# Two-model stack: the scan mixer's chunk tables multiplied in the layout in which they are stored

## The chip, the cores and the metric

The kernel runs on one core of a Trainium2 chip. A core has five engines with instruction queues of their own: TensorE (PE in the profile), VectorE (DVE), ScalarE (ACT), GpSimd (POOL) and SyncE (SP), which here only issues DMAs. The metric is the device time of one execution in microseconds (us).

## What is computed

A stack of two models on 512 positions of 1024 channels in float32. The first model has four layers, each a mixer and a gated feed-forward block: Fourier mixer, scan mixer (S5), dilated attention, Fourier mixer. The second is one layer of four parallel mixers. The change lies in tables of the scan mixer, which are made while the first feed-forward block runs. Cut to that:

```python
def swiglu(h, w_gate_up, w_down):
    gate, up = jnp.split(h @ w_gate_up, 2, axis=-1)
    return (jax.nn.silu(gate) * up) @ w_down

def _s5_direction(u, lam_re, lam_im, log_dt, b_re, b_im, c_re, c_im, reverse):
    ...
    lam_bar = jnp.exp(lam * dt)
    b_bar = ((lam_bar - 1.0) / lam)[..., None] * lax.complex(b_re.astype(f32), b_im.astype(f32))
    bu = lax.complex(jnp.einsum('bsgp,gnp->bsgn', u, b_bar.real),
                     jnp.einsum('bsgp,gnp->bsgn', u, b_bar.imag))
    a = jnp.broadcast_to(lam_bar, bu.shape)
    ...
    _, hs = lax.associative_scan(combine, (a, bu), axis=1, reverse=reverse)
    c = lax.complex(c_re.astype(f32), c_im.astype(f32))
    return jnp.einsum('gpn,bsgn->bsgp', c, hs).real
```

There are 64 groups of 16 channels, each with 64 complex states, in two directions. The kernel steps the scan over chunks of eight positions. For that it needs, for each group, eight powers of lam_bar times b_bar (into the chunk), times c (out of it), and their products (within it).

## The kernel before

Each engine runs a program written out by hand. Every float32 matmul is three: weights and activations are split into a rounded part and a remainder (wh_ and wl_, hh_ and hl_, ah_ and al_). A unit of weights is 128x2048: SyncE loads it into raw_ three units ahead, ScalarE casts it to wh_ two units ahead, VectorE subtracts to get wl_ (the remainder).

**The feed-forward block** (`ffn_tensor`, `ffn_scalar`, `ffn_vector`, `ffn_sync`) works in two halves of the hidden width. A half has eleven gate blocks j = 0 to 10: TensorE multiplies eight tiles for the gate and eight for the up part into two PSUM banks out of four, so block j+2 takes the banks of block j. VectorE scales the gate bank ("ga(j)", htf_ from ps and rs_, which frees that bank), ScalarE applies silu, VectorE multiplies with the up bank and scales, ScalarE writes ah_ and VectorE al_ ("al(j)"). Then the down projection multiplies eight outputs, m = 0 to 7, over all eleven blocks; output 0 comes to block 10's ah_ and al_ last. VectorE adds each to x_.

**The tables** are made by background generators beside it: `prep_sync`, `prep_scalar`, `prep_vector`, `prep_gpsimd` and `prep_tensor`. Each call of `bg()` in an engine's program runs that engine's generator to its next `yield`. A gate block has four such calls on each engine, an output of the down projection three. First the powers are made and copied by POOL into the tables E (s5E_, ten powers) and G (s5G_, eight); then 16 packets of four groups follow, eight steps each, so two gate blocks to a packet. In a packet:

- VectorE and POOL form two complex products, x = 0 (c times E, into P.ce, s5ce_, 128x640) and x = 1 (b times G, into P.wn, s5wn_, 128x512). Of each complex product VectorE multiplies one term and POOL the other ("p.c1", then "p.c2"), and VectorE joins them: four operations on VectorE and two on POOL for each x. x = 1 of a packet starts a call later than x = 0 ends.
- TensorE multiplies s5wn_ with s5ce_ into two banks (32 small matmuls, waiting for both products), and ScalarE and VectorE move the result to s5tk_.
- TensorE transposes s5wn_ in eight steps into two banks, and ScalarE copies them to P.wt (s5wt_).
- SyncE writes s5ce_ to sO, s5wt_ to sW and s5tk_ to sK in DRAM, and loads the next packet's b and c (s5bc_).

The order on each engine is that of its program; a wait holds everything behind it on that engine. What runs on SyncE between the writes are the weight loads.

**The end of the block**: VectorE's outputs go to hx in DRAM, tile by tile (`staged_sync`), and are gathered back as U_ in another layout (`spread`, part 0 after output 3 and parts 1 and 2 at the end). Then `s5_sync` and the scan follow: POOL steps over the chunks' states, and VectorE scales U_ as its parts arrive.

```python
def ffn_vector(K, dv, f):
...
            dv.tt(K.sg[i][:, :], K.gb["g", f, half, j], K.rs[:, :], ALU.mult).then_inc(*dv.up("ga", f, half, j))
            dv.mark("out", "g", f, half, j)
...
            dv.tt(K.al[:, j, :], K.sg[i][:, :], K.ah[:, j, :].bitcast(F32), ALU.subtract).then_inc(*dv.up("al", f, half, j))
            dv.bg()
```

## Time and profile before

| | us |
|---|---|
| median of 3 runs | 2922.12 (2919.21 to 2925.47) |
| profiled execution, its own time | 2919.29 |
| its span on the core | 2917.5 |
| TensorE busy | 2792.2 (96%) |
| VectorE busy | 1572.0 (54%) |
| ScalarE busy | 1135.4 (39%) |
| POOL busy | 341.0 (12%) |

The span is what the trace covers. Engines work side by side, so busy times don't add up to it. The first feed-forward block runs from 94.5 us to 488.5 us; its gate blocks end at 228 us in half 0 and at 423.5 us in half 1.

### The profile page before, as it was taken

The numbers are of one execution on the slowest core, as the hardware profiler recorded it, in microseconds if no ns is written. First come the engines' busy times: TensorE is split into PE (matmuls) and PEld (weight loads), VectorE is DVE, ScalarE is ACT, GpSimd is POOL, SyncE is SP. The second block draws the span as 40 slices with busy tenths as digits, with TensorE's granted clock in tenths as the row PEclk, the third lists the DMA queues.
The fourth block names the chain that finished last, engine by engine and source line by source line (L and its number), as shares of the span: only waits on it lengthen the run. The fifth ranks groups of instructions, "written<-read, shape, count | busy, mean of one in ns | idle before, by whom it ended". The sixth has DMA issues, their size and how long they took to land.

```text
span 2917.5 us, 38672 instructions
## 1 busy us (share of the span) xinstructions
PE 2792.2 (96%) x15536; PEld 2274.7 (78%) x15536; DVE 1572.0 (54%) x2342; ACT 1135.4 (39%) x1792; POOL 341.0 (12%) x426
## 2 busy tenths in 40 slices
PE   9999999599999999999999899999999999999887
PEld 8788888488888877777788588888988888776665
DVE  7876664755434434554535654344644344754656
...
GB/s 142 97 149 169 156 153 248 170 173 109 130 130 122 88 80 108 70 91 80 91 91 91 130 99 100 101 101 99 61 101 100 94 95 101 83 52 37 57 16 46
DMA packets 116020, 307.08 MB, mean 105 GB/s; under 512 B 28176, under 2 KB 73808, under 8 KB 87296
## 3 DMA queue, kind: packets, MB, share of 16 engines
...
q14 instruction: 58, 0.48, 0.0%
HBM read 266.91 MB, written 41.85 MB: 106 GB/s over the span
## 4 chain that ended last, share of the span: by engine, by line
PE 84%; DVE 6%; ACT 4%; POOL 3%; issue 3%; DMA 1%; ACTq 0%; SPq 0%; DVEq 0%; POOLq 0%
PE ps L94 82%; PE ps L99 2%; POOL s_ L121 1%; ACT wh_ L117 1%; DVE wl_ L121 1%; POOL H_ L121 1%; ACT hh_ L117 1%; DVE s5wn_ L121 0%; DVE R_ L121 0%; ACT R_ L117 0%; DMA raw_<-in_w 0%; ACT Pm_ L116 0%; ACT sq_ L117 0%; DMA yb_<-yx 0%; POOL s5G_ L139 0%
## 5 line engine op out<-in xcount | busy, mean ns | idle before, releaser
L94 PE MATMUL ps<-hh_,wh_ 128*128 128x512 f32 x2184 | 867.8, 397 | 4.5 <-DVE hl_ L121 3.3
L94 PE MATMUL ps<-hl_,wh_ 128*128 128x512 f32 x2184 | 854.0, 391 | 0.0
L94 PE MATMUL ps<-hh_,wl_ 128*128 128x512 f32 x2184 | 853.5, 391 | 0.0
L121 DVE TENSOR_TENSOR wl_<-raw_,wh_ 128x2048 fp32r<-128x2048 f32 (+4 forms) x245 | 483.2, 1976 | 506.3 <-ACT wh_ L117 505.8
L117 ACT ACTIVATE wh_<-raw_ 128x2048 fp32r<-128x2048 f32 (+3 forms) x244 | 400.7, 1649 | 352.4 <-PE ps L94 330.1
L94 PEld LDWEIGHTS ps<-hh_,wh_ 128*128 128x128 f32 x2184 | 412.3, 189 | 102.8 <-issue 9.4
L94 PEld LDWEIGHTS ps<-hh_,wl_ 128*128 128x128 f32 x2184 | 412.2, 189 | 87.4
L94 PEld LDWEIGHTS ps<-hl_,wh_ 128*128 128x128 f32 x2184 | 412.7, 189 | 86.5 <-issue 2.9
L94 PE MATMUL ps<-ah_,wh_ 128*128 128x512 f32 x704 | 275.1, 391 | 0.0
L94 PE MATMUL ps<-al_,wh_ 128*128 128x512 f32 x704 | 274.0, 389 | 0.0
L94 PE MATMUL ps<-ah_,wl_ 128*128 128x512 f32 x704 | 274.0, 389 | 0.0
L117 ACT ACTIVATE htf_<-htf_ 128x512 f32<-128x512 f32 x136 | 86.0, 632 | 305.1 <-DVE htf_ L121 303.5
L94 PEld LDWEIGHTS ps<-ah_,wh_ 128*128 128x128 f32 x704 | 132.2, 188 | 28.5 <-issue 1.3
L121 DVE TENSOR_TENSOR htf_<-htf_,ps 128x512 f32<-128x512 f32 x88 | 60.6, 688 | 172.7 <-PE ps L94 131.5
L94 PEld LDWEIGHTS ps<-ah_,wl_ 128*128 128x128 f32 x704 | 132.1, 188 | 27.4
L94 PEld LDWEIGHTS ps<-al_,wh_ 128*128 128x128 f32 x704 | 132.2, 188 | 27.2
L117 ACT ACTIVATE ah_<-htf_ 128x512 fp32r<-128x512 f32 x88 | 55.6, 632 | 241.1 <-DVE htf_ L121 241.1
L121 DVE TENSOR_TENSOR x_<-x_,ps 128x512 f32<-128x512 f32 x104 | 71.2, 684 | 102.6 <-PE ps L94 102.5
L121 POOL TENSOR_TENSOR sql_<-sq_,sqh_ 128x512 fp32r<-128x512 f32 x48 | 77.8, 1621 | 390.0 <-ACT sqh_ L117 390.0
L94 PE MATMUL ps<-wh_,hh_ 128*128 128x512 f32 (+2 forms) x272 | 102.1, 375 | 0.2 <-DVE V_ L128 0.2
L117 ACT ACTIVATE sq_<-x_ 128x512 f32<-128x512 f32 x70 | 43.8, 627 | 145.2 <-DVE x_ L121 138.3
L94 PE MATMUL ps<-wl_,hh_ 128*128 128x512 f32 (+2 forms) x272 | 100.2, 369 | 0.0
...
## 6 DMA issues: line engine op xcount, KB each, us to landing
...
sO<-s5ce_ SPq DMA_DIRECT2D x32, 256.0 KB, 3.8
sW<-s5wt_ SPq DMA_DIRECT2D x16, 512.0 KB, 6.1
sA<-os_ SPq DMA_DIRECT2D x24, 256.0 KB, 2.1
ol_<-sA SPq DMA_DIRECT2D x24, 256.0 KB, 3.9
sT<-sK SPq DMA_DIRECT2D x32, 128.0 KB, 4.1
...
```

The costliest lines, as they stand in the source:

```text
L94: return self.e.matmul(out, lhsT, rhs, start=start, stop=stop, skip_group_check=True)
L99: return self.e.transpose(out, a, ident)
L117: return self.e.activation(out, a, f, bias=bias, scale=scale)
L121: return Nothing() if self.e is None else self.e.tensor_tensor(out, a, b, op)
```

## The change

**x = 1 in the stored layout.** The table G of the powers, with states on the partitions, is transposed once: TensorE does it in eight steps into two banks, ScalarE copies them to P.flat (P.wt's memory), and SyncE writes them to a new DRAM tensor sG. For each packet SyncE then loads b, repeated over the eight powers (s5bt, 512 KB, into P.bx, s5bx_), and gathers the packet's four groups of powers from sG into P.gx (G's memory) with eight DMAs of 16 partitions, 64 KB each (`chunk_sync`). VectorE and POOL multiply bx with gx and write the result straight to P.wt, from which it goes to sW. The eight transposes of s5wn_ per packet and the two copies behind them are gone.

**b for TensorE's product.** TensorE needs b, not the powers, in the old layout: `scaled_b` makes it on POOL in six operations of 128x64 per packet (four products with the factor P.fb, which VectorE copies once, and two sums), into a smaller P.wn. They stand ahead of POOL's first product of x = 1. TensorE's 32 matmuls now wait for P.wn from POOL ("p.wn") in place of the join of x = 1.

**Steps.** A packet has 10 steps for the first, 7 for every fourth, 8 for the others (`steps`). SyncE's queue has in a packet the load of bx and eight gathers more.

**The gather of U_.** `spread(K, sp, 1, ...)`, tiles 3 to 5, now stands ahead of `staged_sync(K, sp, 7)`, the write of the last tile.

Left out below are the host's repeated copy of b, the memory of the new tiles and the DRAM tensor's declaration.

```diff
@@ -936,20 +936,21 @@
-    for _ in range(PREP_FIRST):
-        yield
-    for pc in range(17):
+    for _ in range(PREP_FIRST + 2):
+        yield
+    sp.wait_ge(*K.at("p.gt", 1))
+    sp.dma(d["sG"].rearrange("r b q n -> q (r b) n"), P.flat.rearrange("p (b n) -> p b n", b=8)).then_inc(*K.lane("s5sG").up("p.sG"))
+    yield
+    sp.wait_ge(*K.at("p.w"))
+    sp.dma(P.bx[:, :, :], d["s5bt"][0]).then_inc(*K.lane("s5gx").up())
+    sp.wait_ge(*K.at("p.sG"))
+    chunk_sync(K, sp, 0, range(8))
+    for pc in range(16):
         if pc:
-            un, hf = (pc - 1) // 2, (pc - 1) % 2
-            sp.wait_ge(*K.at("p.wt", pc - 1, 1))
-            sp.dma(d["sW"][un][:, 1024 * hf:1024 * hf + 1024],
-                   P.wt[:, :, :, :].rearrange("p g r x -> p (g r x)")).then_inc(*K.lane("s5sW").up("p.sW", pc - 1))
-            if pc % 4 == 0 and pc < 16:
+            yield
+            if pc % 4 == 0:
                 same_sync(K, sp, pc // 4 - 1)
-        if pc == 16:
-            break
-        yield
-        yield
+            yield
         un, hf = pc // 2, pc % 2
         dst = d["sO"][un].rearrange("p (g r x) -> p g r x", g=8, r=2)
         sp.wait_ge(*K.at("p.f", pc, 0))
@@ -957,18 +958,39 @@
             sp.dma(dst[:, 4 * hf:4 * hf + 4, r, :],
                    P.ce[:, r, :, 1:9, :].rearrange("p g s x -> p g (s x)")).then_inc(*K.lane("s5sO").up("p.sO", pc, r))
         yield
-        yield
         if pc < 15:
-            sp.wait_ge(*K.at("p.f", pc, 1))
+            sp.wait_ge(*K.at("p.wn", pc))
             sp.dma(P.bc[:, :, :, :], d["s5bc"][pc + 1]).then_inc(*K.lane("s5bc").up("p.bc", pc + 1))
         yield
-        yield
+        if pc == 0:
+            yield
+        sp.wait_ge(*K.at("p.f", pc, 1))
+        sp.dma(d["sW"][un][:, 1024 * hf:1024 * hf + 1024], P.flat).then_inc(*K.lane("s5sW").up("p.sW", pc))
+        if pc < 15:
+            sp.dma(P.bx[:, :, :], d["s5bt"][pc + 1]).then_inc(*K.lane("s5gx").up())
+        yield
+        if pc < 15:
+            chunk_sync(K, sp, pc + 1, range(4))
+        yield
+        if pc < 15:
+            chunk_sync(K, sp, pc + 1, range(4, 8))
         yield
         sp.wait_ge(*K.at("p.tk", pc))
         for g in range(4):
             sp.dma(d["sK"][:, 960 * pc + 240 * g:960 * pc + 240 * g + 240],
                    P.tk[32 * g:32 * g + 16, :, :].rearrange("p s x -> p (s x)")).then_inc(*K.lane("s5sK").up(*(("p.sK", pc) if g == 3 else ())))
-        yield
+        for _ in range(steps(pc) - (9 if pc == 0 else 7)):
+            yield
+def chunk_sync(K, sp, pc, powers):
+    for i in powers:
+        sp.dma(K.prep.G[16 * i:16 * i + 16, :, :, :].rearrange("p r s g -> p r (s g)"),
+               bass.AP(K.d["sG"].tensor, 512 * pc + 8192 * i, [[0, 16], [65536, 2], [1, 512]])).then_inc(
+            *K.lane("s5gx").up(*(("p.gx", pc) if i == 7 else ())))
...
@@ -991,10 +1013,14 @@
...
-    for _ in range(PREP_FIRST - 2):
-        yield
+    for _ in range(PREP_FIRST):
+        yield
+    for r in range(2):
+        ac.wait_ge(*K.at("p.gp", r))
+        ac.act(P.flat[:, 512 * r:512 * r + 512], K.mb["p.gp", r], ACT.Copy).then_inc(*ac.up("p.gt", r))
+        ac.mark("out", "p.gp", r)
     for pc in range(16):
-        for _ in range(6):
+        for _ in range(6 - 2 * (pc == 0)):
             yield
         tk = P.tk
...
-        yield
-        if pc:
-            ac.wait_ge(*K.at("p.sW", pc - 1))
-        for r in range(2):
-            ac.wait_ge(*K.at("p.t", pc, r))
-            ac.act(P.wt[:, :, r, :], K.mb["p.t", pc, r].rearrange("p (g x) -> p g x", g=4), ACT.Copy).then_inc(*ac.up("p.wt", pc, r))
-            ac.mark("out", "p.t", pc, r)
-        yield
+        for _ in range(steps(pc) - 6):
+            yield
     yield
@@ -1080,32 +1100,35 @@
     for _ in range(4):
         yield
     dv.wait_ge(*K.at("p.G"))
+    dv.cp(P.fb[:, :, :], pw[:, :, 0, :]).then_inc(*dv.up("p.fb"))
     for pc in range(16):
         for x in range(2):
-            out = (P.ce, P.wn)[x]
+            if x and pc == 0:
+                yield
+                yield
+            out = P.ce[:, 0, :, :, :], P.wt[:, :, 0, :]
             n, v, er, ei, xr, xi = prep_views(P, pc, x)
-            dv.wait_ge(*K.at("p.bc", pc))
+            dv.wait_ge(*K.at(("p.bc", "p.gx")[x], pc))
             dv.wait_ge(*dv.now())
             dv.tt(v[0], xr, er, ALU.mult).then_inc(*dv.up())
-            if pc:
-                if x:
-                    dv.wait_ge(*K.at("p.t", pc - 1, 1))
-                else:
-                    dv.wait_ge(*K.at("p.ab", pc - 1))
-                    dv.wait_ge(*K.at("p.sO", pc - 1, 1))
+            if x:
+                dv.wait_ge(*(K.at("p.sW", pc - 1) if pc else K.at("p.sG")))
+            elif pc:
+                dv.wait_ge(*K.at("p.ab", pc - 1))
+                dv.wait_ge(*K.at("p.sO", pc - 1, 1))
             dv.wait_ge(*dv.now())
             dv.wait_ge(*K.at("p.c1", pc, x))
-            dv.tt(out[:, 0, :, :, :], v[0], v[1], ALU.subtract).then_inc(*dv.up("p.o0", pc, x))
+            dv.tt(out[x], v[0], v[1], ALU.subtract).then_inc(*dv.up("p.o0", pc, x))
             yield
             dv.wait_ge(*K.at("p.o0", pc, x))
             dv.tt(v[0], xr, ei, ALU.mult).then_inc(*dv.up())
             dv.wait_ge(*dv.now())
             dv.wait_ge(*K.at("p.c2", pc, x))
             if x == 0:
-                dv.stt(out[:, 1, :, :, :].rearrange("p g s x -> p (g s x)"), P.t1[:, 0:n], -1.0, P.t2[:, 0:n],
+                dv.stt(P.ce[:, 1, :, :, :].rearrange("p g s x -> p (g s x)"), P.t1[:, 0:n], -1.0, P.t2[:, 0:n],
                        ALU.mult, ALU.subtract).then_inc(*dv.up("p.f", pc, x))
             else:
-                dv.tt(out[:, 1, :, :, :], v[0], v[1], ALU.add).then_inc(*dv.up("p.f", pc, x))
+                dv.tt(P.wt[:, :, 1, :], v[0], v[1], ALU.add).then_inc(*dv.up("p.f", pc, x))
             yield
         yield
         yield
@@ -1115,17 +1138,43 @@
         dv.tt(P.tk[:, 7, :], P.tk[:, 7, :], vb[:, 7, :], ALU.add).then_inc(*dv.up("out", "p.b", pc))
         dv.wait_ge(*dv.now())
         dv.tt(P.tk[:, 7, :], P.tk[:, 7, :], P.dd[:, 16 * pc:16 * pc + 16], ALU.add).then_inc(*dv.up("p.tk", pc))
-        yield
+        for _ in range(steps(pc) - (9 if pc == 0 else 7)):
+            yield
     yield
...
+def steps(pc):
+    return 10 if pc == 0 else 7 if pc % 4 == 3 else 8
+def scaled_b(K, po, pc):
+    P = K.prep
+    t = [P.bt[:, i, :].rearrange("p (g x) -> p g x", g=4) for i in range(2)]
+    fr, fi = (P.fb[:, r, 4 * pc:4 * pc + 4].rearrange("p (g x) -> p g x", x=1).broadcast_to([128, 4, 16]) for r in range(2))
+    br, bi = P.bc[:, 0, :, :], P.bc[:, 1, :, :]
+    po.wait_ge(*K.at("p.fb"))
+    for r, (x, y, op) in enumerate(((br, bi, ALU.subtract), (bi, br, ALU.add))):
+        po.tt(t[0], x, fr, ALU.mult).then_inc(*po.up())
+        po.tt(t[1], y, fi, ALU.mult).then_inc(*po.up())
+        if r == 0 and pc:
+            po.wait_ge(*K.at("p.ab", pc - 1))
+        po.wait_ge(*po.now())
+        po.tt(P.wn[:, r, :, :], t[0], t[1], op).then_inc(*po.up(*(("p.wn", pc) if r else ())))
+        po.wait_ge(*po.now())
 def prep_gpsimd(K, po):
@@ -1153,7 +1202,9 @@
     for pc in range(16):
         for x in range(2):
             n, v, er, ei, xr, xi = prep_views(P, pc, x)
-            po.wait_ge(*K.at("p.bc", pc))
+            if x:
+                scaled_b(K, po, pc)
+            po.wait_ge(*K.at(("p.bc", "p.gx")[x], pc))
             if x:
                 po.wait_ge(*K.at("p.f", pc, 0))
             elif pc:
@@ -1161,7 +1212,7 @@
             po.tt(v[1], xi, ei, ALU.mult).then_inc(*po.up("p.c1", pc, x))
             po.wait_ge(*K.at("p.o0", pc, x))
             po.tt(v[1], xi, er, ALU.mult).then_inc(*po.up("p.c2", pc, x))
-        for _ in range(8):
+        for _ in range(steps(pc)):
             yield
     yield
@@ -1169,31 +1220,32 @@
 def prep_tensor(K, pe):
     P = K.prep
     ce, wn = P.ce, P.wn
-    for _ in range(PREP_FIRST):
-        yield
+    for _ in range(PREP_FIRST + 1):
+        yield
+    pe.wait_ge(*K.at("p.G"))
+    for r in range(2):
+        b = K.mb.take("p.gp", r)
+        pe.wait_ge(*K.after(pe, K.mb, "p.gp", r))
+        for i in range(4):
+            m = pe.tr(b[:, 128 * i:128 * i + 128], P.gx[:, r, 128 * i:128 * i + 128], K.ident)
+        m.then_inc(*pe.up("p.gp", r))
     for pc in range(16):
-        for _ in range(6):
+        for _ in range(6 - (pc == 0)):
             yield
...
         pe.wait_ge(*K.at("p.f", pc, 0))
-        pe.wait_ge(*K.at("p.f", pc, 1))
+        pe.wait_ge(*K.at("p.wn", pc))
...
         pe.mark("p.ab", pc)
-        yield
-        for r in range(2):
-            b = K.mb.take("p.t", pc, r)
-            pe.wait_ge(*K.after(pe, K.mb, "p.t", pc, r))
-            for g in range(4):
-                m = pe.tr(b[:, 128 * g:128 * g + 128], wn[:, r, g, :, :].rearrange("p s x -> p (s x)"), K.ident)
-            m.then_inc(*pe.up("p.t", pc, r))
-        yield
+        for _ in range(steps(pc) - 6):
+            yield
     yield
...
@@ -4256,8 +4314,8 @@
     fourier_sync(K, sp, 0)
     ffn_sync(K, sp, 0)
     prep_end(K, sp)
+    spread(K, sp, 1, "U", range(8))
     staged_sync(K, sp, 7)
-    spread(K, sp, 1, "U", range(8))
     spread(K, sp, 2, "U", range(8))
     fence(K, sp, "prep", *TABLES)
     s5_sync(K, sp)
```

**ScalarE at the first packet.** The place is after gate block 1 of half 0: htf is the gate's buffer, ah the rounded product, wh a cast weight. Before:

```order
L117 ACTIVATE htf1_<-htf1_ 128x512 [waits scalar_done,vector_done]
L117 ACTIVATE ah0_<-htf1_ 128x512 [waits scalar_done,vector_done]
L117 ACTIVATE wh0_<-raw1_ 128x2048 [waits scalar_done,tensor_done,raw1]
L117 ACTIVATE htf0_<-htf0_ 128x512 [waits scalar_done,vector_done]
L117 ACTIVATE ah0_<-htf0_ 128x512 [waits scalar_done,vector_done]
```

And now:

```order
L117 ACTIVATE htf1_<-htf1_ 128x512 [waits scalar_done,vector_done]
L117 ACTIVATE ah0_<-htf1_ 128x512 [waits scalar_done,vector_done]
L117 ACTIVATE wh0_<-raw1_ 128x2048 [waits scalar_done,tensor_done,raw1]
L117 ACTIVATE s5wt_<-ps7 128x512 [waits scalar_done,tensor_done]
L117 ACTIVATE s5wt_<-ps4 128x512 [waits scalar_done,tensor_done]
L117 ACTIVATE htf0_<-htf0_ 128x512 [waits scalar_done,vector_done]
```

The two copies of the transposed powers stand behind the cast of a weight unit.

**SyncE at the first packet.** Weight loads are raw; sO, sW, sK and sG are tensors in DRAM. Before:

```order
L161 DMA raw0_<-in_w 128x2048 [waits vector_done]
L161 DMA sO<-s5ce_ 128x4x128 [waits vector_done]
L161 DMA sO<-s5ce_ 128x4x128
L161 DMA s5bc_<-in_s5bc 128x256 [waits vector_done]
L161 DMA raw1_<-in_w 128x2048
L161 DMA sK<-s5tk_ 16x240 [waits vector_done]
```

And now:

```order
L161 DMA raw0_<-in_w 128x2048 [waits vector_done]
L161 DMA sG<-s5wt_ 128x8x128 [waits scalar_done]
L161 DMA s5bx_<-in_s5bt 128x1024
L161 DMA s5G_<-sG 16x2x512 [waits s5sG]
L161 DMA s5G_<-sG 16x2x512 x7
L161 DMA sO<-s5ce_ 128x4x128 [waits vector_done]
L161 DMA sO<-s5ce_ 128x4x128
L161 DMA s5bc_<-in_s5bc 128x256 [waits gpsimd_done]
L161 DMA raw1_<-in_w 128x2048 [waits vector_done]
```

The write of sG and the gathers that wait for it stand ahead of the write of s5ce_ and of the next weight load.

**VectorE in packet 1**, between two gate blocks of half 0 (htf1 the odd, htf0 the even one). Before:

```order
L121 TENSOR_TENSOR s5t0_<-s5bc_,s5E_ 128x640 [waits vector_done]
L135 SCALAR_TENSOR_TENSOR s5ce_<-s5t0_,s5t1_ 128x640 [waits gpsimd_done,vector_done]
L121 TENSOR_TENSOR htf1_<-ps2,rs_ 128x512 [waits tensor_done]
L121 TENSOR_TENSOR htf1_<-htf1_,ps3 128x512 [waits vector_done,scalar_done,tensor_done]
L121 TENSOR_TENSOR htf1_<-htf1_,rs_ 128x512 [waits vector_done]
L121 TENSOR_TENSOR al0_<-htf1_,ah0_ 128x512 [waits scalar_done]
L121 TENSOR_TENSOR s5t0_<-s5bc_,s5G_ 128x512 [waits vector_done]
L121 TENSOR_TENSOR s5wn_<-s5t0_,s5t1_ 128x512 [waits gpsimd_done,vector_done]
L121 TENSOR_TENSOR wl2_<-raw1_,wh2_ 128x2048 [waits scalar_done]
L121 TENSOR_TENSOR s5t0_<-s5bc_,s5G_ 128x512 [waits vector_done]
L121 TENSOR_TENSOR s5wn_<-s5t0_,s5t1_ 128x512 [waits gpsimd_done,vector_done]
L121 TENSOR_TENSOR htf0_<-ps0,rs_ 128x512 [waits tensor_done]
```

And now:

```order
L121 TENSOR_TENSOR al0_<-htf1_,ah0_ 128x512 [waits scalar_done]
L121 TENSOR_TENSOR s5t0_<-s5bc_,s5E_ 128x640 [waits vector_done,s5bc]
L121 TENSOR_TENSOR s5ce_<-s5t0_,s5t1_ 128x640 [waits gpsimd_done,vector_done,s5sO]
L121 TENSOR_TENSOR wl2_<-raw1_,wh2_ 128x2048 [waits scalar_done]
L121 TENSOR_TENSOR s5t0_<-s5bc_,s5E_ 128x640 [waits vector_done]
L135 SCALAR_TENSOR_TENSOR s5ce_<-s5t0_,s5t1_ 128x640 [waits gpsimd_done,vector_done]
L121 TENSOR_TENSOR s5t0_<-s5bx_,s5G_ 128x512 [waits vector_done,s5gx]
L121 TENSOR_TENSOR s5wt_<-s5t0_,s5t1_ 128x4x128 [waits gpsimd_done,vector_done,s5sW]
L121 TENSOR_TENSOR s5t0_<-s5bx_,s5G_ 128x512 [waits vector_done]
L121 TENSOR_TENSOR s5wt_<-s5t0_,s5t1_ 128x4x128 [waits gpsimd_done,vector_done]
L121 TENSOR_TENSOR htf0_<-ps0,rs_ 128x512 [waits tensor_done]
```

The odd block's htf and al stood between the two products; they now stand ahead of both, and the second product follows the first without other work between.

## Rows read from the trace of the kernel before

**Rows 1.** The page: busy time of each engine, and the chain that ended last by engine.
```profile
PE 2792.2 (96%) x15536; PEld 2274.7 (78%) x15536; DVE 1572.0 (54%) x2342; ACT 1135.4 (39%) x1792; POOL 341.0 (12%) x426
...
PE 84%; DVE 6%; ACT 4%; POOL 3%; issue 3%; DMA 1%; ACTq 0%; SPq 0%; DVEq 0%; POOLq 0%
```
**Rows 2.** Busy time by stretch: length, each engine (instructions), PEclk, DMA share, GB/s.
```profile
130.00:140.00 10.00, 6.72 (x53) 4.94 (x52) 8.45 (x9) 3.03 (x4) 4.96 (x2) 0.83 0.31 106
142.00:228.00 86.00, 86.00 (x479) 70.26 (x478) 65.84 (x76) 26.17 (x35) 29.72 (x15) 1.00 0.49 153
293.50:423.50 130.00, 130.00 (x769) 105.82 (x768) 85.84 (x107) 41.62 (x55) 29.77 (x22) 1.00 0.52 156
```
**Rows 3.** Groups of instructions: busy us, mean ns of one, idle before and releaser.
```profile
L117 ACT ACTIVATE s5wt_<-ps 128x512 f32<-128x512 f32 x32 | 17.3, 595 | 25.7 <-PE ps L99 25.7
L99 PE MATMUL ps<-cst_,s5wn_ 128*128 128x128 f32 x128 | 16.6, 272 | 0.0
```
**Rows 4.** Timeline of TensorE in half 0: start us, us, [idle before, releaser].
```profile
135.84 1.08 PE L94 MATMUL ps<-s5ce_,s5wn_ 64*16 64x128 f32 x32 [3.28 <-DVE s5wn_ L121]
...
236.96 0.39 PE L94 MATMUL ps<-ah_,wh_ 128*128 128x512 f32 x1
```
**Rows 5.** Waits of VectorE from 140 to 300 us: total, times, longest us.
```profile
DVE x_ L121 <- PE ps L94: 0.3, 1, 0.3
```
**Rows 6.** Timeline of VectorE in half 0.
```profile
131.17 2.28 DVE L121 TENSOR_TENSOR wl_<-raw_,wh_ 128x2048 fp32r<-128x2048 f32 x1
...
135.61 0.68 DVE L121 TENSOR_TENSOR htf_<-ps,rs_ 128x512 f32<-128x512 f32 x1
...
231.74 0.69 DVE L121 TENSOR_TENSOR al_<-htf_,ah_ 128x512 fp32r<-128x512 f32 x1 [0.70 <-ACT ah_ L117]
```
**Rows 7.** Waits of VectorE from 300 to 425 us.
```profile
DVE wl_ L121 <- ACT wh_ L117: 17.2, 6, 3.2
```
**Rows 8.** Timelines at the end of half 1's gate blocks: VectorE, then TensorE.
```profile
428.11 0.69 DVE L121 TENSOR_TENSOR al_<-htf_,ah_ 128x512 fp32r<-128x512 f32 x1 [0.70 <-ACT ah_ L117]
...
430.31 0.39 PE L94 MATMUL ps<-ah_,wh_ 128*128 128x512 f32 x1
```
**Rows 9.** Timeline of ScalarE in half 0.
```profile
128.99 1.90 ACT L117 ACTIVATE wh_<-raw_ 128x2048 fp32r<-128x2048 f32 x1
```
**Rows 10.** DMA issues (KB, median us to landing); sW's landings; SyncE's timeline.
```profile
sO<-s5ce_ SPq DMA_DIRECT2D x32, 256.0 KB, 3.8
sW<-s5wt_ SPq DMA_DIRECT2D x16, 512.0 KB, 6.1
...
s5bc_<-in_s5bc SPq DMA_DIRECT2D x15, 128.0 KB, 2.0
...
DMA to landing us min/median/max: 2.6/6.1/10.3
...
143.57 1.73 SPq L161 DMA_DIRECT2D sK<-s5tk_  x4
```
**Rows 11.** Timeline of POOL: products in half 0, and a 128x64 operation of the scan.
```profile
131.34 3.08 POOL L121 TENSOR_TENSOR s5t_<-s5bc_,s5G_ 128x512 f32<-128x512 f32 x1 [4.50 <-DVE s5wn_ L121]
...
148.58 1.11 POOL L121 TENSOR_TENSOR s5t_<-s5bc_,s5G_ 128x512 f32<-128x512 f32 x1 [1.01 <-DVE s5ce_ L135]
...
507.33 0.32 POOL L121 TENSOR_TENSOR s_<-H_,l_ 128x64 f32<-128x64 f32 x1
507.72 0.25 POOL L121 TENSOR_TENSOR s_<-s_,H_ 128x32 f32<-128x32 f32 x1
```
**Rows 12.** Timeline of VectorE: a first product of half 0's down projection.
```profile
285.31 0.83 DVE L135 SCALAR_TENSOR_TENSOR s5ce_<-s5t_ 128x640 f32<-128x640 f32 x1 [1.30 <-POOL s5t_ L121]
```
**Rows 13.** Timelines as the scan starts: VectorE, then POOL.
```profile
505.49 1.32 DVE L121 TENSOR_TENSOR U_<-U_,rs_ 128x1024 f32<-128x1024 f32 x1 [10.51 <-DMA U_<-hx]
...
505.81 1.11 POOL L121 TENSOR_TENSOR s_<-s_,H_ 128x32 f32<-128x32 f32 x1
...
510.89 1.21 POOL L121 TENSOR_TENSOR s_<-s_,H_ 128x32 f32<-128x32 f32 x1
```

More of the change, by code:

```diff
@@ L3847, in _s5 @@
     bc = np.ascontiguousarray(np.stack(b, 1).transpose(2, 0, 1, 3, 4))
+    bt = np.stack(b[:2]).reshape(2, 128, 16, 4, 16).transpose(2, 4, 0, 3, 1).reshape(16, 1, 16, 2, 512)
+    bt = np.broadcast_to(bt, (16, 8, 16, 2, 512)).reshape(16, 128, 2, 512)
     ds = np.zeros((4, 32, 16, 16), np.float32)
@@ L4032, in memory @@
         with ExitStack() as s2:
+            P.wn = K.sb(s2, "s5wn", [128, 2, 4, 16])
+            P.fb = K.sb(s2, "s5fb", [128, 2, 64])
+            P.bt = K.sb(s2, "s5bt", [128, 2, 64])
             ffn_memory(K, s2, 0)
@@ L4287, in two_model_stack @@
 def two_model_stack(nc, d):
-    for nm, shape in (("sW", [8, 128, 2048]), ("sT", [4, 128, 2048]), ("sO", [8, 128, 2048]), ("sK", [16, 64 * 240]),
+    for nm, shape in (("sW", [8, 128, 2048]), ("sT", [4, 128, 2048]), ("sO", [8, 128, 2048]), ("sK", [16, 64 * 240]), ("sG", [2, 4, 128, 128]),
                       ("hx", [8, 128, 512]), ("yx", [8, 128, 512]), ("sB", [16, 128 * BN]), ("sA", [24, 128, 512])):
```

30 lines of the change are left out of this document (17 added, 13 removed).

## The prediction

> **What bounds the kernel now.** I read the page first: TensorE is busy 96% of the span and carries 84% of the chain that ended last [rows 1], which says that instructions taken off TensorE shorten the kernel. Then the stretches in which the tables are made, the feed-forward block before the scan. From 142 us on TensorE is busy without a gap in both halves [rows 2], so each transpose group there is on the path: 128 transposes take 0.272 us of engine time each [rows 3], started back to back eight in about 0.87 us, which is also what the chain of waits charges a group. The one hole is at packet 0: TensorE stands 3.28 us for VectorE's second product [rows 4], and the granted clock over 130 to 140 us is 0.83 [rows 2].
>
> The page does not tell how close the next engine is. VectorE's waits do: in 140 to 300 us it waits for TensorE 0.3 us in all [rows 5], though TensorE has no gap either. So in the first half VectorE goes at its own pace. It sets TensorE's end through the gate products: a bank that gate block j+2 needs is freed by the product "ga(j)", and the down projection needs all eleven "al" results. The last of these starts at 231.74 and lasts 0.69 us, so it is ready at 232.43; TensorE asks for it at 236.96 [rows 4, 6]. The margin is 4.5 us. In the second half VectorE does have slack (17.2 us of waiting for ScalarE's weight cast, in 6 places [rows 7]), but the same margin is only 430.31 less 428.80, which is 1.5 us [rows 8].
>
> **The change, part by part.** All figures are against the profiled execution (2919.29 us, span 2917.5, 2.8 us under the median of 2922.12).
>
> *Transposes.* Sixteen groups become one: 15 x 0.87 = 13.1 us off TensorE. Five of the old groups lie in the first half ahead of that last "al", two in the rest of that half, six in the second half's gate blocks, three after them. ScalarE loses 32 copies of 0.595 us [rows 3]; it is not on the path in the first half.
>
> *Packet 0.* The table of powers now has to travel. ScalarE's two copies stand behind the weight cast that starts at 128.99 and lasts 1.90 [rows 9]: end about 130.9 + 1.2 = 132.1. SyncE then writes 512 KB to DRAM. A transfer of that size to DRAM lands after 2.6 us at best, 6.1 in the median and 10.3 at worst [rows 10]; with nothing else of the tables in flight yet I take the middle of the first two, 4.3: 136.4. Then eight gathers are issued at 1.73/4 = 0.43 us each and the last lands about 2.0 us later (the row of 128 KB) [rows 10]: 141.9. Bounds 140.2 and 145.5, the first with a write of 2.6, the second with 6.1 and a gather of 3.8, the row of 256 KB. VectorE comes to the second product at about 133.5, after the weight remainder that starts at 131.17 [rows 6], and is then stuck: behind its wait are queued ga(2), al(2) and everything after, and for ga(2) TensorE waits with gate block 4. The second product is four operations of 0.7 us and two POOL products of 1.11 us that nothing covers [rows 11], 5.0 in all. So ga(2), at 135.61 before [rows 6], starts at 146.9: VectorE is 11.3 us late (9.6 to 14.9). TensorE's old stall of 3.28 us goes, since the packet's matmuls now wait for POOL alone, but the place of the stall only moves.
>
> *Packets 1 to 3.* Before, ga and al stood between the first product and the second, and POOL's first half of the second product ran beneath them. Now the remainder, the end of the first product and all of the second stand in one run ahead of an even ga. POOL has six more operations there, at 0.32 us [rows 11] and about 0.39 from start to start: 2.4 us, ahead of its 1.11 us product. VectorE covers 1.5 us of that with two operations of its own. The first product's POOL part now starts together with the weight remainder; such a pair took POOL 3.08 us where the same shape took 1.11 elsewhere [rows 6, 11]. I count 1.0 for that. In sum 2.4 + 1.1 - 1.5 + 1.0 = 3.0 us a packet, 9 in three (3 to 10.8). Packet 4 has al(9) under its POOL work and costs nothing: the 1.3 us that its first product otherwise waits for POOL [rows 12] pays for what is left.
>
> What the row shows is that a POOL operation beside VectorE's two-input remainder nearly triples [rows 11]. The Trainium skill, page "SBUF — State Buffer", section "Who interferes with whom", says that a VectorE instruction with two SBUF inputs and a GpSimd instruction that reads SBUF take a shared port in turn, each for the whole instruction. By that rule each of the six new operations can be held for a whole VectorE operation, and the same holds the other way round; the trace agrees for the long operations and shows none of 64 columns beside a VectorE stream here. What it gives is the third rival.
>
> *First half, sum.* al(10) ends at 232.43 + 11.3 + 9 = 252.7. TensorE could ask for it at about 230 (five groups and the old stall less, one group and its wait for the powers more) but gets it 15.8 us later than its 236.96 of before. The waits at blocks 4 and after let the clock fall as at packet 0, where 0.17 of 10 us was lost [rows 2] after one wait; I add 1.5. Term: **+17.3** (8 to 24). The rest of that half is paced by TensorE, where VectorE catches up: two groups less, **-1.7**.
>
> *Second half.* TensorE would save 6 x 0.87 = 5.2 us, ScalarE no longer waits for transposes, and VectorE's 17.2 us of waits [rows 7] go. But each packet's new run costs it about 1.3 to 3 us, and its packets start up to one step earlier, so more of them fall ahead of the last "al", against a margin of 1.5. I put the two engines level: **0** (-5.2, if TensorE sets the pace, to +4). The three groups after that: **-2.6**.
>
> *Gather of tiles 3 to 5.* Before, VectorE scales the late tiles beside POOL's scan: 1.32 us at 505.49 beside a POOL operation that took 1.11 us where its like takes 0.25, and once more at 510.89 [rows 13]. With tiles 3 to 5 gathered before the last write, that part is over before the scan starts: 0.86 for the first and 0.96 for the second, **-1.8** in all (0, if other late tiles take their place, to -2.5). SyncE's queue is the only one it is moved on; the last write goes eight issues of 0.43 us later, 3.4 us, which was hidden behind the same gathers.
>
> *Free.* The bx loads and gathers add 1 MB a packet; the DMA share is 0.49 to 0.52 [rows 2]. The weight loads behind them on SyncE go some 3 us later (seven issues of 0.43); a load runs for the unit three ahead and is cast two ahead, so a whole gate block covers it. Were that cover gone, VectorE's remainder would be up to 3 us late in a packet.
>
> Sum: 17.3 - 1.7 + 0 - 2.6 - 1.8 = **+11.2 us**, 2930.5 on the profiled execution and 2933 on the median's footing. All bounds on one side give -5 and +24.
>
> **Rivals.** *A: TensorE's saving comes through.* POOL's six operations fall into its gaps, and the table arrives early, so VectorE is late by a few us only. With a delay of D at the last "al" the first half gives D - 4.5 + 1.5, the rest -6.1 and the second half 0 to -5: the sign turns at D = 9.1 us with the second half level. For it speaks TensorE's 96% [rows 1]; against it two transfers through DRAM in front of a VectorE that waits for nothing. With D = 3 and -4 in the second half: -10, 2912; with no delay, no wait that lowers the clock and the full second half: -4.5 - 6.1 - 5.2 = -16, 2906. This is the rival on the other side. *B: only the packet-0 delay counts* (11.3 + 1 for the packets, the contention smaller than I put it): 12.3 - 4.5 + 1.5 - 6.1 = +3, 2925. *C: the ports decide.* Each of the six operations waits half of the time for a VectorE operation of 0.7 us: 2.1 us more a packet, 6 in the first half and about 3 in the second: +20, 2942.
>
> **How the numbers follow.** Forecast 0.48, A 0.20, B 0.20, C 0.12. Some 0.2% (5.8 us) is what a measurement of this kernel can tell from no change, so the line runs at 2916 and 2928: A is faster (0.20); B and a small part of the forecast are the same (0.24); the rest is slower (0.56). The range from 2910 to 2943 holds the forecast with its bounds, B, most of C and the nearer half of A; left out are 0.10 below and 0.06 above.
>
> **What would show it.** Right: VectorE idle 6 to 12 us before its first product from s5bx_, TensorE waiting at gate blocks 4, 6, 8, 10 for VectorE's htf_, and the down projection's first halt at about 252. POOL's 128x64 operations well over 0.32 us beside VectorE would say C. If TensorE is gapless from 142 to 228 us, A. If it only halts at block 4 and the down projection starts near 241, B. The scan's first operations at 0.25 us each would show the gather's term. The step that I trust least is the second half: one packet's VectorE run there of 23 us or more would cost what TensorE saves.

## The result and the profile after

The changed kernel takes 2936.46 us (median of five runs, 2932.52 to 2938.13) against 2922.12 before; the ratio is 1.0047, 95% interval 1.0036 to 1.0059. It is 14.3 us slower; the forecast was 2933, 11 us slower. The profiled execution has a span of 2930.8 us, 13.3 more than before. In the fences below, as ahead of the prediction, a timeline row gives start us, us, engine, line, operation and, in brackets, the idle time ahead of it and its releaser.

The page of the changed kernel (busy time by engine, then the chain by engine):

```profile
PE 2785.0 (95%) x15416; PEld 2262.4 (77%) x15416; DVE 1579.7 (54%) x2343; ACT 1119.2 (38%) x1762; POOL 409.2 (14%) x522
...
PE 78%; DVE 8%; POOL 5%; ACT 4%; issue 4%; DMA 1%; ACTq 0%; SPq 0%; DVEq 0%; POOLq 0%
```

TensorE is busy 7.2 us less than in [rows 1], yet its part of the chain fell from 84% to 78%; VectorE's and POOL's rose by two each. By stretch, in the columns of [rows 2]:

```profile
142.00:228.00 86.00, 76.51 (x401) 60.46 (x401) 56.41 (x67) 20.53 (x26) 37.05 (x33) 0.94 0.58 179
...
293.50:423.50 130.00, 130.00 (x759) 105.34 (x745) 96.10 (x109) 33.06 (x42) 67.70 (x59) 1.00 0.69 202
423.50:488.50 65.00, 58.19 (x307) 46.99 (x306) 44.77 (x55) 16.61 (x21) 30.25 (x28) 0.95 0.70 209
```

From 142 to 228 us, where TensorE had no gap, it now stands 9.5 us. Its halts (stretches in which it waits idle) from the gate blocks on, in order of time:

```profile
148.01 0.80 PE L94 MATMUL ps<-hh_,wh_ 128*128 128x512 f32 x1 [4.88 <-DVE htf_ L121]
...
194.20 0.66 PE L94 MATMUL ps<-s5ce_,s5wn_ 64*16 64x128 f32 x32 [1.09 <-POOL s5wn_ L121]
199.56 0.50 PE L94 MATMUL ps<-hh_,wh_ 128*128 128x512 f32 x1 [1.76 <-DVE htf_ L121]
225.33 0.50 PE L94 MATMUL ps<-hh_,wh_ 128*128 128x512 f32 x1 [1.26 <-DVE htf_ L121]
252.34 0.79 PE L94 MATMUL ps<-ah_,wh_ 128*128 128x512 f32 x1 [8.24 <-DVE al_ L121]
446.97 0.80 PE L94 MATMUL ps<-ah_,wh_ 128*128 128x512 f32 x1 [6.82 <-DVE al_ L121]
...
509.41 5.85 PE L94 MATMUL ps<-U_,raw_ 128*128 128x128 f32 x50 [1.42 <-DVE U_ L121]
```

All but one name VectorE: the gate product at blocks 4, 8 and 10 (and 0.49 us at 6), then al of block 10 in either half. The one at 194.20 names POOL: packet 2's small matmuls wait 1.09 us for P.wn. These five up to 228 us add up to the 9.5. The two matmuls behind al of block 10 stood at 236.96 and 430.31 before [rows 4, 8], so the kernel is 15.4 us late at the first and 16.7 at the second. The last row is the first matmul of the scan mixer, which before is this one:

```profile
493.90 8.98 PE L94 MATMUL ps<-U_,raw_ 128*128 128x128 f32 x64 [1.42 <-DVE U_ L121]
```

So 15.5 us are lost by the scan mixer's first matmul. At the end of the scan it is 15.9 (POOL copies the scan's result at 574.02 before, 589.89 now); the whole span shows 13.3. The 2.6 us between come back behind the scan, where the change touches nothing and executions differ by several us. VectorE in packets 0 and 1:

```profile
142.06 0.69 DVE L121 TENSOR_TENSOR s5t_<-s5bx_,s5G_ 128x512 f32<-128x512 f32 x1 [8.98 <-DMA s5G_<-sG]
144.02 0.69 DVE L121 TENSOR_TENSOR s5wt_<-s5t_ 128x512 f32<-128x512 f32 x1 [1.26 <-POOL s5t_ L121]
...
147.27 0.68 DVE L121 TENSOR_TENSOR htf_<-ps,rs_ 128x512 f32<-128x512 f32 x1
...
169.76 0.69 DVE L121 TENSOR_TENSOR s5wt_<-s5t_ 128x512 f32<-128x512 f32 x1 [2.81 <-POOL s5t_ L121]
...
173.04 0.68 DVE L121 TENSOR_TENSOR htf_<-ps,rs_ 128x512 f32<-128x512 f32 x1
...
251.60 0.69 DVE L121 TENSOR_TENSOR al_<-htf_,ah_ 128x512 fp32r<-128x512 f32 x1 [0.70 <-ACT ah_ L117]
```

VectorE waits 8.98 us for the gathers; ga(2), 135.61 before [rows 6], starts at 147.27. From there to ga(4) it is 25.77 us where it was 22.86: ga(4) before is

```profile
158.47 0.68 DVE L121 TENSOR_TENSOR htf_<-ps,rs_ 128x512 f32<-128x512 f32 x1
```

In the changed kernel, what holds the row at 169.76 is POOL:

```profile
161.29 3.32 POOL L121 TENSOR_TENSOR s5t_<-s5bc_,s5E_ 128x640 f32<-128x640 f32 x1 [12.46 <-DVE s5ce_ L121]
164.69 1.61 POOL L121 TENSOR_TENSOR s5bt_<-s5bc_,s5fb_ 128x64 f32<-128x64 f32 x2
166.44 0.68 POOL L121 TENSOR_TENSOR s5wn_<-s5bt_ 128x64 f32<-128x64 f32 x1
167.20 0.66 POOL L121 TENSOR_TENSOR s5bt_<-s5bc_,s5fb_ 128x64 f32<-128x64 f32 x2
167.94 0.32 POOL L121 TENSOR_TENSOR s5wn_<-s5bt_ 128x64 f32<-128x64 f32 x1
168.34 1.29 POOL L121 TENSOR_TENSOR s5t_<-s5bx_,s5G_ 128x512 f32<-128x512 f32 x1
```

Its second product for x = 0 takes 3.32 us beside the weight remainder, the six operations of `scaled_b` run from 164.69 to 168.26, and only then comes the product that VectorE needs.

### The profile page after: what moved, and what is told of

Its sections match the earlier page's. It is cut to its first block, busy times and chain, and to the rows that moved or that the text cites. A ratio compares the mean times of both kernels' runs of the same rounds, so it can differ in the third digit from the quotient of the medians.

```text
span 2930.8 us, 38642 instructions
## 1 busy us (share of the span) xinstructions
PE 2785.0 (95%) x15416; PEld 2262.4 (77%) x15416; DVE 1579.7 (54%) x2343; ACT 1119.2 (38%) x1762; POOL 409.2 (14%) x522
## 4 chain that ended last, share of the span: by engine, by line
PE 78%; DVE 8%; POOL 5%; ACT 4%; issue 4%; DMA 1%; ACTq 0%; SPq 0%; DVEq 0%; POOLq 0%
PE ps L94 77%; POOL s_ L121 1%; DVE htf_ L121 1%; POOL s5t_ L121 1%; PE ps L99 1%; ACT wh_ L117 1%; DVE wl_ L121 1%; ACT htf_ L117 1%; DVE s5t_ L121 1%; POOL H_ L121 1%; DMA sK<-s5tk_ 1%; ACT hh_ L117 0%; DVE R_ L121 0%; POOL s5bt_ L121 0%; DVE s5bx_ L121 0%
## 5 line engine op out<-in xcount | busy, mean ns | idle before, releaser
L94 PE MATMUL ps<-hh_,wh_ 128*128 128x512 f32 x2184 | 868.4, 398 | 12.3 <-DVE htf_ L121 8.4
L94 PEld LDWEIGHTS ps<-hh_,wh_ 128*128 128x128 f32 x2184 | 412.8, 189 | 112.5 <-DVE htf_ L121 10.3
L94 PEld LDWEIGHTS ps<-ah_,wh_ 128*128 128x128 f32 x704 | 132.9, 189 | 44.7 <-DVE al_ L121 15.9
```

The costliest lines, as they stand in the source:

```text
L94: return self.e.matmul(out, lhsT, rhs, start=start, stop=stop, skip_group_check=True)
```

## The experiments

Twelve kernels. Beyond the scan mixer's first matmul one execution differs from the next by several us whatever the kernel (from that mixer's reciprocal norm to the next one's it took 212.1 to 218.0 us in these traces, at granted clocks of 0.92 to 0.96 in its second part), so the columns on the left say more on a cause than the median. The kernel before had medians of 2920.7 to 2922.1 beside them. Differences under 4 us between medians are not read. In the two columns of halves an empty field is a place without a halt; the kernel before has no halt there either, its figures are the times of the same matmuls. The columns on the left hold the start of each execution too: ga(0), which no edit touches, starts between 110.0 and 111.6 us in all but two of the traces (111.14 before, 110.87 in the changed kernel; 113.36 in e2 and 112.42 in e10). So differences under 1.5 us in them are not read, and of e2 and e10 some 2 us are start alone.

| kernel | TensorE past al(10), half 0 | half 1 | scan mixer's first matmul | median | against before, 95% |
|---|---|---|---|---|---|
| before | 236.96 | 430.31 | 493.90 | 2922.12 | |
| changed | 252.34 | 446.97 | 509.41 | 2936.46 | 1.0036 to 1.0059 |
| copies ahead of the cast (e1) | 250.54 | 445.06 | 507.46 | 2934.59 | 1.0029 to 1.0062 |
| copies ahead of silu(1) (e5) | 243.70 | 439.70 | 502.84 | 2931.83 | 1.0025 to 1.0045 |
| scaled_b behind x = 1 (e2) | | 459.58 | 533.11 | 2954.54 | 1.0096 to 1.0130 |
| e1 and e2 (e3) | | 457.96 | 530.35 | 2955.24 | 1.0099 to 1.0133 |
| scaled_b between (e6) | 247.12 | 436.53 | 497.76 | 2928.42 | 1.0016 to 1.0037 |
| e5 and e6 (e7) | 237.65 | 427.37 | 488.33 | 2920.00 | 0.9981 to 1.0000 |
| before, no transposes (e8) | | | 481.51 | 2907.60 | 0.9940 to 0.9970 |
| e7 and a second buffer (e9) | 236.65 | 426.82 | 489.39 | 2916.73 | 0.9974 to 0.9996 |
| e9, old gather order (e10) | 238.13 | 428.64 | 489.63 | 2916.00 | 0.9978 to 1.0002 |
| e9 realigned (e11) | no halt | 417.98 | 480.56 | 2909.13 | 0.9943 to 0.9967 |
| changed, realigned (e12) | 239.72 | 436.37 | 499.83 | 2929.97 | 1.0015 to 1.0040 |
| before, new gather order (e4) | | | 494.71 | 2921.06 | 0.9988 to 1.0007 |

**The trip of packet 0 through DRAM.** e1 moves ScalarE's two copies one call ahead, e5 two:

```diff
-    for _ in range(PREP_FIRST):
+    for _ in range(PREP_FIRST - 2):
         yield
     for r in range(2):
         ac.wait_ge(*K.at("p.gp", r))
```

> The changed kernel with one step moved: ScalarE's two copies of the transposed powers stand one background call earlier, ahead of silu(1) and of the weight cast that they stood behind. Theory (packet 0's trip through DRAM makes VectorE late, and VectorE sets TensorE's end in the first half): TensorE's transposes end at about 120.3, ScalarE stands idle there, so the write of sG starts near 121.5 instead of 131.8, the gathers land near 132 instead of 142, VectorE's idle of 8.98 us at packet 0 falls under 1 us, and the first halt of the down projection moves from 252.3 to about 243; total 7 to 10 us less than the changed kernel, about 2928. Rival (POOL's added work is what costs, the trip is only the first of several waits that would follow anyway): the packet-0 idle goes but the down projection still halts past 249, total 0 to 3 us less.

> The changed kernel with ScalarE's two copies of the transposed powers two background calls earlier, ahead of silu(1), where ScalarE stands idle from 116 to 126 us. (One call earlier put them only ahead of the weight cast: the write of sG left 1.4 us earlier and the down projection's first halt ended 1.8 us earlier.) Theory (delay at packet 0 passes through VectorE one to one): sG leaves near 122, the gathers land near 132, VectorE, there at 133.1, does not wait; ga(2) near 138 in place of 147.3, the first halt of the down projection ends near 243.3 in place of 252.3, the second half is unchanged; total 8 to 10 us below the changed kernel, about 2927. Rival (something else at packet 0 holds VectorE, SyncE's queue with a weight load or the landing of bx): ga(2) stays past 144.

The diff is e5's; e1 has PREP_FIRST - 1. In e1 I had the place wrong: one call earlier the copies still stand behind ah(1), only ahead of the cast. sG left 1.4 us earlier, VectorE's wait fell from 8.98 to 5.82, and the down projection's halt ended 1.8 us earlier. In e5 the copies run at 120.65, the gathers are there in time, and VectorE's first operation of x = 1 follows the weight remainder directly, without a wait:

```profile
131.31 2.29 DVE L121 TENSOR_TENSOR wl_<-raw_,wh_ 128x2048 fp32r<-128x2048 f32 x1 [1.11 <-ACT wh_ L117]
133.71 1.59 DVE L121 TENSOR_TENSOR s5t_<-s5bx_,s5G_ 128x512 f32<-128x512 f32 x1
...
138.67 0.68 DVE L121 TENSOR_TENSOR htf_<-ps,rs_ 128x512 f32<-128x512 f32 x1
```

ga(2) is 8.6 us earlier, and TensorE's end of the halt in half 0 8.64 us earlier: the delay passed through one to one, as the theory has it (the start of this execution was 0.5 us later). By the scan mixer 6.6 us are left, and the median is 4.6 us below the changed kernel, less than the 8 to 10 expected; part of that is the variation behind the block.

**POOL's six operations.** e2 moves `scaled_b` behind both products for x = 1; e3 is e1 and e2 together; e6 moves it, from packet 1 on, between the two products for x = 0:

```diff
-            if x:
+            if x and pc == 0:
                 scaled_b(K, po, pc)
...
             po.tt(v[1], xi, ei, ALU.mult).then_inc(*po.up("p.c1", pc, x))
+            if x == 0 and pc:
+                scaled_b(K, po, pc)
```

> The changed kernel with POOL's six operations per packet (scaled_b) moved behind POOL's two products for x = 1, nothing else. Theory (the six stand ahead of a product that VectorE waits for, 3 us a packet in the run of packets 1 to 3 and some in the second half): VectorE's waits of 2.81 us for POOL before the first join of x = 1 fall to about 1.1, al(10) of the first half comes 5 to 7 us earlier, about 246, the halt of 6.8 us in the second half shrinks by half or more; total 7 to 10 us less than the changed kernel, about 2928. Rival (the six are cheap where they stand, the run of both products in one piece is what costs): under 2 us less in the first half, total within 3 us of the changed kernel.

> The changed kernel with both steps of the two others: ScalarE's copies one call earlier and POOL's six operations behind its products for x = 1. Theory: the two delays lie one behind the other on VectorE, so they add until the first half's al(10) meets TensorE: VectorE about 9.5 + 6 us earlier, al(10) near 237, TensorE asks for it at about 231 to 233, so some 4 us of halt are left; total 15 to 19 us less than the changed kernel, 2917 to 2921, level with the kernel before or a little below it. Rival (another wait is next: TensorE's small matmuls now wait longer for scaled_b, or the contention with VectorE stays): total no more than 10 us below the changed kernel.

> The changed kernel with POOL's six operations moved, from packet 1 on, between POOL's two products for x = 0, where POOL stands idle for 12 us before VectorE's first join; packet 0 as it was. (Behind the products for x = 1 they came 2.4 us or more after the gather and TensorE's small matmuls waited 13.4 us for them at packet 0 and 1 to 3 us at most others.) Theory (the six ahead of a product that VectorE waits for cost 2 to 3 us a packet): the wait of 2.81 us before the first join of x = 1 falls to about 1.1, al(10) of the first half 5 to 8 us earlier, the second half's halt of 6.8 us shrinks by 3 or more; total 8 to 10 us below the changed kernel, about 2927. Rival (the run of both products in one piece costs by itself, whatever POOL does): under 2 us less in the first half.

e2 and e3 were misses: some 18 us slower than the changed kernel. VectorE's waits did shrink, but I had not followed who waits for the result. TensorE's small matmuls stand early in its program and need P.wn, and behind the products for x = 1 that meant the gather too. TensorE in e2:

```profile
150.10 1.08 PE L94 MATMUL ps<-s5ce_,s5wn_ 64*16 64x128 f32 x32 [13.43 <-POOL s5wn_ L121]
...
228.14 0.66 PE L94 MATMUL ps<-s5ce_,s5wn_ 64*16 64x128 f32 x32 [2.59 <-POOL s5wn_ L121]
```

The largest such waits in e2 are this 13.43 and 7.50 us at the last packet (515.30). So the place ahead of the products, which costs VectorE, all but spares TensorE: there it waits once, the 1.09 us at 194.20. In e6 the six run in a hole of POOL, earlier than either. VectorE in packet 1, then TensorE's two halts for al:

```profile
167.77 0.69 DVE L121 TENSOR_TENSOR s5wt_<-s5t_ 128x512 f32<-128x512 f32 x1 [1.28 <-POOL s5t_ L121]
...
247.12 0.79 PE L94 MATMUL ps<-ah_,wh_ 128*128 128x512 f32 x1 [8.09 <-DVE al_ L121]
...
436.53 0.50 PE L94 MATMUL ps<-ah_,wh_ 128*128 128x512 f32 x1 [0.48 <-DVE al_ L121]
```

The wait of 2.81 falls to 1.28, a packet takes 24.24 us in place of 25.77, half 0 gains 5.2 us, and the second half's halt all but goes. The median is 8.0 us below the changed kernel, as expected. So the six cost 1.5 us a packet in half 0, and they are the cause of the second half's halt.

**Both cured.**

> The changed kernel with both moves of the two others. Theory: the delays lie one behind the other on VectorE, so the gains add until TensorE is the one that comes last: first halt of the down projection near 237, second half's halt under 4 us; total 16 to 20 us below the changed kernel, 2916 to 2920, a little below the kernel before. Rival (each move hides the other, since they cure the same wait): no more than 12 us below the changed kernel.

The gains add: 14.7 us in half 0 (8.6 and 5.2 alone; 0.8 of the 14.7 is an earlier start), 21.1 by the scan mixer, 16.5 in the median. TensorE still halts 8.05 us in half 0, so VectorE still sets its end.

**The transposes alone.** e8 is the kernel before without them; ScalarE copies the product as it is (the waits that go with it are left out here):

```diff
-            ac.act(P.wt[:, :, r, :], K.mb["p.t", pc, r].rearrange("p (g x) -> p g x", g=4), ACT.Copy).then_inc(*ac.up("p.wt", pc, r))
+            ac.act(P.wt[:, :, r, :], P.wn[:, r, :, :, :].rearrange("p g s x -> p g (s x)"), ACT.Copy).then_inc(*ac.up("p.wt", pc, r))
...
-                m = pe.tr(b[:, 128 * g:128 * g + 128], wn[:, r, g, :, :].rearrange("p s x -> p (s x)"), K.ident)
```

> The kernel before with TensorE's eight transposes per packet left out; ScalarE copies the untransposed product to s5wt_ instead, so sW holds the wrong layout. It shows what the 128 transposes alone are worth while VectorE and POOL work as before. Theory: 4.35 us of the groups lie ahead of the first half's last al, inside its margin of 4.5, and in the second half ScalarE's copies no longer wait for TensorE, so VectorE can follow: 12 to 14 us below the kernel before, 2908 to 2910. Rival (VectorE is the bound in both halves and gives TensorE nothing): under 7 us.

The scan mixer's first matmul in e8:

```profile
481.51 7.36 PE L94 MATMUL ps<-U_,raw_ 128*128 128x128 f32 x64 [1.42 <-DVE U_ L121]
```

12.4 us by the scan mixer, 13.3 in the median (ratio 0.9940 to 0.9970): what the removal is worth where nothing else is added. The first theory holds, the rival of a VectorE that gives nothing does not.

**The run in one piece**, that is x = 1 directly behind x = 0 on VectorE, without a gate product between. e9 gives POOL's first product for x = 1 a buffer of its own, so that neither of VectorE's joins waits; e11 and e12 draw packet 0 out to 12 steps, which puts ga to al back between x = 0 and x = 1 (the first lines are e9's and e11's, the last two e11's and e12's):

```diff
+            t = P.t3[:, :].rearrange("p (g n) -> p g n", g=4) if x else v[1]
+            po.tt(t, xi, ei, ALU.mult).then_inc(*po.up("p.c1", pc, x))
...
-    return 10 if pc == 0 else 7 if pc % 4 == 3 else 8
+    return 12 if pc == 0 else 7 if pc in (4, 5, 6, 7, 11, 15) else 8
```

> The changed kernel with ScalarE's copies ahead of silu(1), POOL's six operations between its products for x = 0, and one more buffer of 128x512 (s5t3_) for POOL's first product for x = 1, so that POOL runs it without waiting for the join of x = 0 and starts its second one before VectorE's first join of x = 1. Theory (VectorE still sets the first half: with both moves alone its packet takes 24.24 us, 1.27 and 1.25 us of it waits for POOL's products, and the down projection still halts 8.05 us): both waits go, a packet takes 21.7 us, under TensorE's pace, the halt of the down projection falls under 2 us, and some 7 us come off: 2912 to 2914, 0.25% or more below the kernel before. Rival (VectorE's operations and POOL's now stand beside each other and hold each other by as much as the waits were): a packet still takes over 23 us, total within 3 us of 2920.

> The kernel with both moves and the second buffer, with packet 0 drawn out to 12 steps, so that gate products (ga to al) stand between x = 0 and x = 1 of each packet in the first half, as in the kernel before; packets 3 to 7 make up for it (8, 7, 7, 7, 7), so that the second half keeps its steps. In the kernel it starts from a packet still took 23.9 us, since VectorE's operations and POOL's held each other (1.8 to 2.0 us in place of 0.7 to 0.8 for three of them). Theory (that contention comes from the run in one piece): a packet takes under 22.6 us, TensorE's pace, al(10) of the first half near 230, the halt of 7.1 us there falls under 2 us; total 5 to 7 us less, 2910 to 2912, 0.3% or more below the kernel before. Rival (the order doesn't matter, VectorE simply has too much to do in the first half): the halt stays over 5 us, total 2915 or more.

> The changed kernel with that one step: packet 0 in 12 steps, so that gate products stand between x = 0 and x = 1 of each packet in the first half. Copies, POOL's six operations and buffers are as in the changed kernel. Theory (the delays are those of VectorE's order: at packet 0 nothing but the product waits for the gather, in the others POOL works beneath ga and al): x = 1 of packet 0 stands behind al(2), at about 140, and waits 2 us for the gather; a packet takes about 23 us in place of 25.8; al(10) near 235 in place of 252.3; second half as in the changed kernel; total 14 to 18 us less than the changed kernel, 2918 to 2922. Rival (the six operations hold VectorE wherever they stand): a packet still takes over 24.5 us, total 2925 or more.

In e9 the rival came true in the trace. The waits for POOL's products are gone, but two of VectorE's operations got longer, and a packet takes 23.9 us, 0.3 less than in e7. Packet 1 in e9:

```profile
154.16 1.97 DVE L121 TENSOR_TENSOR s5t_<-s5bc_,s5E_ 128x640 f32<-128x640 f32 x1
156.16 1.80 DVE L135 SCALAR_TENSOR_TENSOR s5ce_<-s5t_ 128x640 f32<-128x640 f32 x1
158.06 1.81 DVE L121 TENSOR_TENSOR s5t_<-s5bx_,s5G_ 128x512 f32<-128x512 f32 x1
159.97 0.69 DVE L121 TENSOR_TENSOR s5wt_<-s5t_ 128x512 f32<-128x512 f32 x1
```

The same second and third operation in e7:

```profile
155.41 0.83 DVE L135 SCALAR_TENSOR_TENSOR s5ce_<-s5t_ 128x640 f32<-128x640 f32 x1
156.34 0.69 DVE L121 TENSOR_TENSOR s5t_<-s5bx_,s5G_ 128x512 f32<-128x512 f32 x1
```

The first one took 1.97 us in e7 too (153.41), and in the changed kernel (163.33), so only two grew, by 2.1 us in all, against 2.5 us of waits that went; the expectation of e11 counts three. Each of the three has both inputs in SBUF, and POOL's products read SBUF beside them (155.59, 1.69 us, and 158.04). The Trainium skill, page "SBUF — State Buffer", section "Who interferes with whom", has this as one port that the two take in turn, an instruction at a time; the trace agrees, with 1.80 and 1.81 us where 0.83 and 0.69 stand with POOL waiting.

In e11 gate products stand between x = 0 and x = 1 again, and the same work fits beneath ga and al: ga(4) to ga(6) takes 22.5 us, TensorE's pace, and the first half has no halt at all. The two gate products, then the stretch:

```profile
155.41 0.68 DVE L121 TENSOR_TENSOR htf_<-ps,rs_ 128x512 f32<-128x512 f32 x1
...
177.93 0.68 DVE L121 TENSOR_TENSOR htf_<-ps,rs_ 128x512 f32<-128x512 f32 x1
...
142.00:228.00 86.00, 86.00 (x467) 70.09 (x466) 62.32 (x78) 24.60 (x30) 34.29 (x40) 1.00 0.63 191
```

This is the version that beats both kernels: 2909.13 us, 0.45% below the kernel before and 0.9% below the changed one. It lies 13.0 us below the kernel before, e8 13.3: with VectorE's delays out of the way, the change brings what the transposes are worth. Of e12, which has the new order alone, half came: half 0 gains 12.6 us, short of the 17 expected, since VectorE reaches the gather earlier than I said and still waits 4.47 us, and a packet takes 24.2 us and not 23. The second half keeps its halt (7.67 us). Its median, 6.5 us below the changed kernel, is less than the 9.6 us at the scan mixer's first matmul.

**The gather of tiles 3 to 5.** e4 makes this edit in the kernel before, e10 undoes it in e9:

```diff
+    spread(K, sp, 1, "U", range(8))
     staged_sync(K, sp, 7)
-    spread(K, sp, 1, "U", range(8))
```

> The kernel before with only the gather of tiles 3 to 5 moved ahead of the last write. Theory: the scan's stretched POOL operations (1.11 and 1.21 us where their like takes 0.25) go, the scan is 1 to 1.8 us shorter, and nothing else moves: total 1 to 2 us less than the kernel before, which its timing cannot show but the stretch from the scan's first POOL operation to its last can (68.6 us before). Rival (the last write and the gather behind it come later by the eight issues and something waits for them): the end of the scan mixer comes no earlier, or later by up to 2 us.

> The kernel with both moves and the buffer, with the gather of tiles 3 to 5 behind the last write, as in the kernel before. Theory (the moved gather takes one of two stretched POOL operations out of the scan): the stretch from the scan's first POOL operation to its last is 0.8 to 1 us longer than with the moved gather, 68.6 us as in the kernel before, total 1 us more. Rival (the moved gather is worth nothing to the whole): the scan's stretch differs but the total stays within 1 us, or is lower.

From the scan's first POOL operation to the copy of its result: 68.61 us before and 68.90 in e10, with the old order; 67.83 in e4, 67.64 in the changed kernel, 67.63 in e9. So the moved gather shortens this stretch by 0.8 to 1.3 us. But its start moves by more: it comes 9.9 to 14.0 us after the mixer's first matmul in these traces. Counted from that matmul, the scan ends after 77.7 us in e4 and 80.1 before, but after 80.1 in e9 and 78.8 in e10, with the old order. In the whole nothing shows: e9 and e10 differ by 0.7 us the wrong way, within their spread.

## Why the prediction was right, and where it was not

**Packet 0: right.** ScalarE's copies run to 131.73 (132.1 forecast), the last gather is there at 142.06 (141.9), ga(2) starts at 147.27 (146.9). 11.7 us late against 11.3, and e5 shows the cause.

**Packets 1 to 3: right in size, mixed in kind.** 25.77 less 22.86 is 2.9 us a packet against 3.0. Of it e6 gives 1.5 to the six operations; the rest is the run in one piece, which e11 and e12 undo by order alone. Between ga(4) and ga(6) only 1.8 us came on top, since that packet took 24.0 us before. The three make 7.6 us where I had 9, and packet 4, which I put at nothing, adds 0.6 (23.46 us from ga(8) to ga(10) against 22.86). al(10) ends at 252.29 (252.7).

**First half: right.** TensorE resumes at 252.34, and the second half starts 15.2 us late (308.68 against 293.47) where 17.3 - 1.7 = 15.6 was the sum. The clock's share was as forecast: the rest of that half, with two groups less, is only 0.2 us shorter, and over 252 to 262 us the granted clock is 0.82 where it was 1.00.

**Second half: the term that was mis-sized.** I put 0 for the gate blocks and -2.6 after them. They gave +1.5 (16.7 less 15.2) and -1.2. VectorE was not level with TensorE: TensorE waited 6.82 us for al(10), because in the last packets of the half, which begin a step earlier, the run with `scaled_b` falls ahead of an even ga, as in the first half. From ga(6) to ga(8) VectorE took 27.24 us, 23.49 before and 24.76 in e6; after e6's move the halt is 0.48. And a halt costs clock here too: 0.79 over 446 to 456, where it was 1.00. I had counted that in the first half only.

**The gather: right for the scan's own stretch, worth nothing by its end.** Of the two stretched operations [rows 13] none is left at the start, but one of 1.18 us stands later, at 532.80, and the scan is 1.0 us shorter where I had 1.8. It also starts later: 12.8 us after the mixer's first matmul, 11.5 before. So it ends 0.4 us later, counted from that matmul, where -1.8 was forecast. ScalarE's first copy to H_ stands behind a load of the finished tables, and the chain there waits for the last write of s5tk_:

```profile
500.00 0.49 SPq L161
500.53 0.46 SPq L161
501.03 0.42 SPq L161
501.50 14.86 DMA sK<-s5tk_
```

That write left at 500.00, 18 us later than before (481.92 there), with the block itself 15.5 late. The last packet's x = 1 (490.48) waited 6.64 us for gathers whose second half stood behind a write to hx and the first gather of U_ on SyncE. Why the write of s5tk_ took 14.86 us where the median is 3.3 no run shows.

**The sum: in part luck.** To the end of the scan the terms came to +15.9 where I had +11.2. Some 2.6 us of that came back behind the scan, which I had not forecast and which no run ties to the change. Two of my bounds are also added up wrongly: the parts that I name give 22.7 and not 24 at the top of the first half, and -4.0 and not -5 with everything on the low side.

**A loose reading.** That VectorE hardly waits for TensorE [rows 5] is right, but it does not wait for nothing: from 140 to 232 us, before, it waits 12.3 us for ScalarE's silu and ah_, 5.2 for POOL's products and 3.4 for the weight cast. Its pace is partly theirs.

The rivals: A, TensorE's saving coming through, needed a VectorE that is under 9.1 us late; e7, e9 and e11 are that case (ga(10) is 5.1 and 4.1 us late in the first two and 5.3 early in e11), and e7 lies at the kernel before, e11 below it. What I gave for the transposes, 13.1 us, e8 puts at 12.4 to 13.3. C named the ports as a price on the six operations; they took 3.6 us in place of 2.4 in packet 1, so it is at most 1.2 of the 1.5; no run separates it.
